# A hybrid state-space and attention layer: store waits moved to the first overwriting, casts moved into the scan, denominators behind the turned tile, and the rotary step in three operations

## The edit

Five things are changed. (1) The waits for the stores of `szb` and `UT` leave the head of the attention on ScalarE and VectorE, and stand at the first instruction that overwrites what is stored: ScalarE's third `PT` buffer, VectorE's `VA1` ones, and the sync engine's reload of `VA1`. (2) Of the eight cast transfers that were issued just ahead of the scan three stay; the other five (two parts of the third head pair's weights, `wza`, `wglu` and `wps`) go between scan steps, and those that already stood in the scan shift by some steps. (3) ScalarE evacuates the turned tile before it computes denominators. (4) The rotary step multiplies once by both factors into `rp` (two operations, for q and k) and adds once, where it had two pairs of multiplications and an addition. (5) The last head pair also copies its sums to SBUF (`num3`, f32) and multiplies once, as the other three do.

```diff
-    M.rp = [sb("rp%d" % i, at + 4352 + 512 * i, [128, 8, 16], F32) for i in range(2)]
+    M.rp = [sb("rp%d" % i, at + 4352 + 1024 * i, [128, 8, 2, 16], F32) for i in range(2)]
+    M.num3 = sb("num3", at + 4352, [128, 512], F32)
...  sync engine, v_orders
+            if hp == 1:
+                for i, n in enumerate((96, 80, 80)):
+                    Y.wait_ge(S("d_szb%d" % i), n)
...  GpSimd
-        for blk in range(5):
+        for blk in range(3):
             store_WA(2, blk)
-        w_in_cols(wza_d, 512, 512, "c_wa3")
-        rows(wglu_d, "w_glu", "c_late")
-        rows(wps_d, "w_proj_ssm", "c_late")
...
         for k in range(128):
-            if k % 8 == 4 and k < 44:
-                store_WA(3, k // 8)
+            if k in (3, 8):
+                store_WA(2, 3 + k // 8)
+            if k == 13:
+                w_in_cols(wza_d, 512, 512, "c_wa3")
+            if k in (19, 24, 29, 34, 39):
+                store_WA(3, (k - 19) // 5)
             if k == 44:
+                rows(wglu_d, "w_glu", "c_late")
+            if k == 50:
+                rows(wps_d, "w_proj_ssm", "c_late")
+            if k == 56:
                 rows(wpa_d, "w_proj_attn", "c_late")
-            if k in (52, 60, 68, 76):
-                i = (k - 52) // 8
+            if k in (62, 68, 74, 80):
+                i = (k - 62) // 6
...  TensorE, products
-                if 1 <= a <= 12:
+                if a:
                     T.wait_ge(S("numc"), 2 * a)
                     T.wait_ge(S("rden"), 3 * a - 1)
-                elif a:
-                    T.wait_ge(S("fin"), 12 + 2 * (a - 12))
...  ScalarE
-        for i, n in enumerate((96, 80, 80)):
-            A.wait_ge(S("d_szb%d" % i), n)
-        A.wait_ge(S("d_ut"), 16)
...
+                if hp < 3 and 3 <= t < 19:
+                    qk_evac(16 * (hp + 1) + t - 3)
                 if t >= 2 and GLIST[t - 2][0] == "F":
                     denominators(4 * hp + GLIST[t - 2][1])
-                if hp < 3 and 3 <= t < 19:
-                    qk_evac(16 * (hp + 1) + t - 3)
...
+                    elif q == 2:
+                        A.wait_ge(S("d_ut"), 16)
...  VectorE, rotate
             for k, (lo, hi) in enumerate(((0, 6), (6, 8))):
-                tt(rp[:, lo:hi, :], q[:, lo:hi, 0:16], M.rope[:, k, i, 1].unsqueeze(1).broadcast_to([128, hi - lo, 16]),
-                   ALU.mult).then_inc(S("rp"), 1)
-            V.wait_ge(S("rp"), 4 * n + 2)
-            for k, (lo, hi) in enumerate(((0, 6), (6, 8))):
-                tt(q[:, lo:hi, 0:16], q[:, lo:hi, 0:16], M.rope[:, k, i, 0].unsqueeze(1).broadcast_to([128, hi - lo, 16]),
-                   ALU.mult).then_inc(S("rp"), 1)
-            V.wait_ge(S("rp"), 4 * n + 4)
+                tt(rp[:, lo:hi], q[:, lo:hi, 0:16].unsqueeze(2).broadcast_to([128, hi - lo, 2, 16]),
+                   M.rope[:, k, i].unsqueeze(1).broadcast_to([128, hi - lo, 2, 16]), ALU.mult).then_inc(S("rp"), 1)
+            V.wait_ge(S("rp"), 2 * n + 2)
             qh = q[:, :, 0:16].rearrange("p b (h d) -> p b h d", h=2)
-            tt(qh, qh, rp[:].rearrange("p b (h d) -> p b h d", h=2)[:, :, ::-1, :], ALU.add).then_inc(S("rope"), 1)
+            tt(qh, rp[:, :, 0].rearrange("p b (h d) -> p b h d", h=2),
+               rp[:, :, 1].rearrange("p b (h d) -> p b h d", h=2)[:, :, ::-1, :], ALU.add).then_inc(S("rope"), 1)
...  VectorE, ahead of the attention
-        for i, n in enumerate((96, 80, 80)):
-            V.wait_ge(S("d_szb%d" % i), n)
...
-        V.wait_ge(S("d_ut"), 16)
...  VectorE, in the attention
                 if hp == 0 and t == 4:
+                    V.wait_ge(S("d_ut"), 16)
+                    for i, n in enumerate((96, 80, 80)):
+                        V.wait_ge(S("d_szb%d" % i), n)
...
-                if hp < 3 and t >= 1 and t <= NG and GLIST[t - 1][0] == "F":
+                if 1 <= t <= NG and GLIST[t - 1][0] == "F":
...
-                    if hp < 3:
-                        V.wait_ge(S("numc"), 2 * a + 2)
-                        tt(M.HB[hp][:, qsl], M.num[:], M.rden[:], ALU.mult).then_inc(S("fin"), 1)
-                        continue
-                    for hh in range(2):
-                        rows = slice(64 * hh, 64 * hh + 64)
-                        tt(M.HB[hp][rows, qsl], ps[6 + hh][rows, :], M.rden[rows, :], ALU.mult).then_inc(S("fin"), 1)
+                    V.wait_ge(S("numc"), 2 * a + 2)
+                    num = M.num if hp < 3 else M.num3
+                    tt(M.HB[hp][:, qsl], num[:], M.rden[:], ALU.mult).then_inc(S("fin"), 1)
```

More of the change, by code:

```diff
@@ L666, in gpsimd_program @@
         for k in range(128):
-            if k % 8 == 4 and k < 44:
-                store_WA(3, k // 8)
+            if k in (3, 8):
[4 more added lines that the diff above has]
+                store_WA(3, (k - 19) // 5)
             if k == 44:
+                rows(wglu_d, "w_glu", "c_late")
+            if k == 50:
+                rows(wps_d, "w_proj_ssm", "c_late")
+            if k == 56:
                 rows(wpa_d, "w_proj_attn", "c_late")
-            if k in (52, 60, 68, 76):
-                i = (k - 52) // 8
+            if k in (62, 68, 74, 80):
+                i = (k - 62) // 6
                 w_in_cols(wg_d[i], (4096, 5120, 4608, 5632)[i], 512, "c_late")
-            if k == 84:
+            if k == 86:
                 rows(wo_d, "w_out", "c_late")
@@ L972, in tensor_program @@
             elif m == 6:
-                T.wait_ge(S("fin"), 20)
+                T.wait_ge(S("numc"), 32)
+                T.wait_ge(S("rden"), 48)
             if kind in ("yf", "yb"):
@@ L1226, in denominators @@
             if a:
-                A.wait_ge(S("fin"), a if a < 12 else 12 + 2 * (a - 12))
+                A.wait_ge(S("fin"), a)
             else:
@@ L1511, in vector_program @@
                         V.wait_ge(S("fin"), a)
-                    else:
-                        V.wait_ge(S("d_ut"), 16)
+                    num = M.num if hp < 3 else M.num3
                     for hh in range(2):
                         rows = slice(64 * hh, 64 * hh + 64)
-                        V.tensor_copy(out=M.num[rows, :], in_=ps[6 + hh][rows, :]).then_inc(S("numc"), 1)
+                        V.tensor_copy(out=num[rows, :], in_=ps[6 + hh][rows, :]).then_inc(S("numc"), 1)
                 if t >= 2 and GLIST[t - 2][0] == "F":
@@ L1520, in vector_program @@
                     V.wait_ge(S("rden"), 3 * a + 3)
-                    if hp < 3:
-                        V.wait_ge(S("numc"), 2 * a + 2)
-                        tt(M.HB[hp][:, qsl], M.num[:], M.rden[:], ALU.mult).then_inc(S("fin"), 1)
-                        continue
-                    for hh in range(2):
-                        rows = slice(64 * hh, 64 * hh + 64)
-                        tt(M.HB[hp][rows, qsl], ps[6 + hh][rows, :], M.rden[rows, :], ALU.mult).then_inc(S("fin"), 1)
-        V.wait_ge(S("fin"), 20)
+                    V.wait_ge(S("numc"), 2 * a + 2)
+                    num = M.num if hp < 3 else M.num3
+                    tt(M.HB[hp][:, qsl], num[:], M.rden[:], ALU.mult).then_inc(S("fin"), 1)
+        V.wait_ge(S("fin"), 16)
         for m, (kind, n) in enumerate(LATE):
```

## The computation

```python
# x (8, 2048, 1024) f32; per item, w_in is 1024 x 6144
h = rms_norm(x, norm_w)
u_a, z_a, q, k, v, z_b, g = split(h @ w_in)
q = rope_partial(rms_norm(q, q_norm_w), pos)      # 3 patterns x 8 heads x 64; rotary on 16 of 64
k = rope_partial(rms_norm(k, k_norm_w), pos)      # 8 heads x 64
for (window, dilation) in ((128, 1), (512, 4), (2048, 16)):
    o, lse = dilated_band_attention(q[pattern], k, v, window, dilation)   # exp, band mask, / denominators
attn = sum over patterns of softmax(lse) * o
y_b = (attn * silu(z_b)) @ w_proj_attn
y_s = gelu(bidir_s5(u_a, ...))                    # two-way scan over 2048 tokens, 32 groups x 64 states
val, gate = split(y_s @ w_glu + b_glu)
y_a = (val * sigmoid(gate) * silu(z_a)) @ w_proj_ssm
x + (sigmoid(g_a) * y_a + sigmoid(g_b) * y_b) @ w_out
```

## The kernel as it stood

| | us |
|---|---|
| median of 3 runs (lowest, highest) | 845.38 (844.28, 846.43) |
| the profiled execution, its own time | 846.82 |
| span of its slowest core | 845.7 |
| spans of the 8 cores | 828.0 to 845.7 |
| busy of TensorE, VectorE, ScalarE, GpSimd in that span | 714.6, 498.9, 412.0, 478.9 |

### Profiler output for the unedited kernel

The page is one execution under the profiler, slowest core; times in us unless marked ns, Lnnn a source line. Parts: engine busy times, 40 slices in busy tenths (PEclk is TensorE's granted clock), DMA queues, the critical chain, the costliest instruction groups (busy, mean ns, idle before and its releaser), DMA issues.

```text
span 845.7 us, 18747 instructions; the slowest of 8 cores (828.0 to 845.7 us)
## 1 busy us (share of the span) xinstructions
PE 714.6 (84%) x5785; PEld 402.3 (48%) x5785; DVE 498.9 (59%) x1003; ACT 412.0 (49%) x838; POOL 478.9 (57%) x941
## 2 busy tenths in 40 slices
PE   0566789896798799889978987879998998998986
PEld 0534456443455565555544554637443443443432
DVE  1469879893489669967884643472833343342442
ACT  3579664673468657856773444544521121120220
POOL 2699999961999999999999999300000000000000
PEclk9999999998799799989997998999999999999999
DMA  8849654347961327355563292146800601403204
GB/s 190 220 139 165 80 69 113 119 73 95 135 93 15 76 33 107 59 112 81 91 142 124 85 197 93 51 137 190 297 1 0 186 14 50 151 1 98 102 1 149
DMA packets 108665, 87.47 MB, mean 103 GB/s; under 512 B 78336, under 2 KB 93016, under 8 KB 106712
## 3 DMA queue, kind: packets, MB, share of 16 engines
q1 hardware_dynamic: 80088, 65.27, 28.3%
q0 software_dynamic: 25504, 16.52, 15.8%
q10 hardware_dynamic: 2976, 4.49, 1.6%
HBM read 83.66 MB, written 33.54 MB: 139 GB/s over the span
## 4 chain that ended last, share of the span: by engine, by line
PE 63%; DVE 10%; ACT 9%; DMA 8%; issue 7%; SPq 3%; DVEq 0%; ACTq 0%
PE ps L308 63%; DMA szb_d<-szb 3%; SPq L352 2%; ACT PT L1251 2%; DVE xnb L1324 2%; DVE qbf L1318 1%; DMA zal<-za_d 1%; DVE HB L1318 1%; DMA xin<-x 1%; DMA szr<-szb_d 1%; DMA za_d<-zas 1%; ACT rden L1231 1%; ACT rden L1230 1%; DVE ps L1318 1%; DVE nst L1331 1%
## 5 line engine op out<-in xcount | busy, mean ns | idle before, releaser
L308 PE MATMUL ps<-WA,xnT 128*128 128x128 bf16 (+1 forms) x1024 | 162.1, 314 | 22.9 <-DVE qbf L1318 20.1
L308 PEld LDWEIGHTS ps<-WA,xnT 128*128 128x128 bf16 x1024 | 79.6, 102 | 95.5 <-issue 49.8
L308 PE MATMUL ps<-xnT,wg 128*128 128x512 bf16 x512 | 115.7, 379 | 0.1
L1311 ACT ACTIVATE sga<-ps,bias 128x512 f32<-128x512 f32 x32 | 22.0, 688 | 137.3 <-PE ps L308 137.1
L1318 DVE TENSOR_TENSOR PT<-PT,s_band 128x1024 bf16<-128x1024 bf16 (+2 forms) x64 | 56.3, 880 | 45.1 <-ACT PT L1251 44.8
L1251 ACT ACTIVATE PT<-ps 128x1024 bf16<-128x1024 f32 (+2 forms) x64 | 61.4, 959 | 40.6 <-PE ps L308 39.9
L308 PEld LDWEIGHTS ps<-xnT,wg 128*128 128x128 bf16 x512 | 50.0, 98 | 60.7 <-issue 0.5
L308 PE MATMUL ps<-QKT 64*128 64x128 bf16 (+3 forms) x624 | 49.7, 286 | 23.0 <-ACT PT L1251 9.1
L502 POOL TENSOR_TENSOR SX<-SUE,PRE 128x64 bf16<-128x64 f32 x127 | 68.8, 542 | 0.0
L308 PE MATMUL ps<-wo,mixT 128*128 128x512 bf16 x256 | 57.6, 387 | 10.7 <-DVE mixT L1318 10.7
L502 POOL TENSOR_TENSOR PRE<-M,NEWR 128x128 f32<-128x128 f32 x127 | 63.3, 498 | 0.0
(11 more groups left out here) (193 smaller groups left out, 1502.7 us busy)
## 6 DMA issues: line engine op xcount, KB each, us to landing
xin<-x SPq DMA_DIRECT2D x16, 512.0 KB, 8.0
xres<-x SPq DMA_DIRECT2D x16, 512.0 KB, 4.0
out<-xres SPq DMA_DIRECT2D x16, 512.0 KB, 4.8
VA<-vtok SPq DMA_DIRECT2D x64, 64.0 KB, 3.2
wg_d<-w_in POOLq DMA_DIRECT2D x4, 1024.0 KB, 8.6
za_d<-zas ACTq DMA_DIRECT2D x16, 256.0 KB, 2.1
zal<-za_d SPq DMA_DIRECT2D x16, 256.0 KB, 3.3
wg<-wg_d SPq DMA_DIRECT2D x4, 1024.0 KB, 12.6
```

What stands on the lines that cost most here:

```text
L308: return T.matmul(out, lhsT, rhs, start=start, stop=stop, skip_group_check=True)
L1311: A.activation(out=M.sga[n % 2][:], in_=pt[:], func=AF.Sigmoid, bias=M.bgate[:, k:k + 1]).then_inc(S(kind), 1)
```

## Expected

The prediction took TensorE to bound most of the kernel, except three places around the change. Its terms, 20 (head) + 8 (rotary step) + 4 (last head pair) - 2 (casts and loads) = 30 us, gave 815 us, range 804 to 827.

## Timing with the edit

The edit saved 1.2% of the run time.

The changed kernel takes 837.01 us in the median against 845.38 us before: 0.9879 of the time before, 95% interval 0.9852 to 0.9907. The forecast was 815 us, 804 to 827. It is faster by about 10 us, a third of what was forecast. The medians in this text include a few executions disturbed by a reduced clock, while the ratios leave them out.

What follows compares the result with a forecast made beforehand.

Steps and rivals of the forecast that it cites:

- The head, forecast at 20 us: Head of the attention: moved waits, a shorter earlier store and TensorE's start after the pause together gain 20 us.
- the 14.7 us store: Last store of `szb` before ScalarE's first exponential: with the waits moved, its 14.7 us go almost whole.
- an earlier store: Head of the attention, ScalarE's small buffer: with five casts later, 9.98 us shrinks to some 4; 4 us counted gained.
- TensorE's slow start: After the pause at the attention's head, 17.19 us for 152 matmuls: may give back 1 to 2 us.
- The rotary step, forecast at 8 us: Two operations fewer save 0.35 to 0.4 us per tile: 4 us in the first stage, 4 in the attention.
- The last head pair, forecast at 4 us: Last head pair: sums' banks free sooner and the turned tile evacuated first, a gain of 4 us.
- The forecast's rows: Last head pair: banks free after multiplications of 0.68 and 0.70 us before, after logarithms of 0.59 and 0.60 us now.
- The casts, forecast at a loss of 2 us: Casts in the scan lengthen it, and the late part waits for other loads; 2 us given back.
- the scan's slack as the way to a loss: Five more casts delay the scan beyond its slack, the late part waits: 850 us; slower given 0.02.

Runs made afterwards that it cites:

- rotary step alone: The kernel before with only the rotary step of three operations put in; 846.44 us, 1.0006 of the time before.
- waits and casts: The kernel before with the store waits moved and GpSimd's casts placed as in the changed kernel; 835.68 us, 0.9894 of the time before.
- all but casts: The changed kernel with GpSimd's casts back where they were before; 843.57 us, 0.9952 of the time before.
- changed, five-operation rotary: The changed kernel with the rotary step of five operations put back; 834.14 us, 0.9858 of the time before.

## Afterwards

### Why the prediction was wrong: the waits paid half, the rotary step nothing

**The main cause of the measured gain is the removed store waits ahead of the attention.** With those waits alone moved to the first overwriting, the kernel took 838.4 us, 0.9894 of the time before (0.9857 to 0.9932); the whole change gives 0.9879 (0.9852 to 0.9907). Everything else in the change adds up to nothing that can be measured. Two steps of the forecast failed: the store waits at the head were priced at almost their whole length, and the rotary step was priced without the contention of VectorE with GpSimd.

**The head, forecast at 20 us, gave about 10.** The forecast took the 14.7 us store that the chain showed on the slowest core, added 4 us for an earlier store on which ScalarE waited for its small buffer, and 1 to 2 us of TensorE's slow start. This last term came about: in some ten microseconds after the pause TensorE did 72 matmuls where it had done 64, about 1 us at 0.11 us each (an estimate from 152 matmuls in 17.19 us before and 199 in 21.27 us after). Three things were wrong with the rest. First, the end of the store was not the whole bound. ScalarE's first exponential went from 215.0 us to 204.5 on that core, 10.5 us, because the state work of VectorE ahead of it now sets it and ends at 202.6 us (in the median of the cores 2.2 us later than before). Second, the earlier store hardly shrank, 9.98 to 7.99 us on the chain, and ScalarE's wait for it from 4.7 to 2.8 us: the three casts that stay in front of the scan are issued at 183.4 us, just ahead of it, where the kernel before issued its first three at 181.6 us. Five later casts could not help a store at 184 us, and none of the 4 us arrived: VectorE's last state operation started at 201.2 us on that core before and at 202.3 us after. Third, the slowest core was taken for the kernel. The time of the first exponential differs from core to core, and with it what the stores cost:

| core | 0 | 1 | 2 | 3 | 4 | 5 | 6 | 7 |
|---|---|---|---|---|---|---|---|---|
| first exponential before, us | 206 | 216 | 215 | 212 | 212 | 206 | 212 | 215 |
| the same after | 203 | 205 | 200 | 204 | 203 | 201 | 203 | 204 |
| span before, us | 828.0 | 843.6 | 835.0 | 838.7 | 836.0 | 832.7 | 838.3 | 845.7 |
| span after | 828.1 | 830.2 | 827.6 | 834.7 | 829.2 | 824.1 | 828.9 | 836.0 |

On core 0 the first exponential moved least, by 3 us, and the core gained nothing. The rest follows only loosely, each column being one execution: core 5 moved by 5 us and gained 8.6. Two of the three cores that started at 215 us or later were the slowest two; once the stores no longer count, all cores start within 5 us of each other.

**The rotary step, forecast at 8 us, gave none.** The forecast priced three operations from rows of similar ones and got 0.35 to 0.4 us less per tile. The two wider products, 346 and 211 ns, would have allowed that: with the addition at its old 300 ns the work falls by 325 ns per tile, and 0.1 us of idle time goes with the second pair of products. The addition did not stay at its price: it took 300 ns with one input in PSUM (the memory that TensorE writes), and 578 ns in the mean once both inputs lay in SBUF (the core's working memory), up to 2.9 us. So five operations of 1182 ns became three of 1135 ns, 3 us of work over 64 tiles, and with 6.7 us less of idle time VectorE saved under 10 us where 24 were forecast. None of it reached the end. In the first stage, where half of the 8 us was counted, the last rotary addition started at 117.0 us in the median of the cores before, at 116.8 us in the change and at 117.4 us with the rotary step alone. What slows the addition is GpSimd. With the arithmetic of GpSimd's scan cut to one of 32 groups, the median of that addition in the attention fell from 408 to 300 ns, while in the first stage, where GpSimd works as before, it stayed at 778 ns. The waiting goes both ways: GpSimd's scan lasted 320.4 us before and 323.7 us with the rotary step alone, and 331.9 us in the change against 328.6 us with the old rotary step in it (medians of 8 cores). The rotary step alone made 1.0006 of the time before (0.9963 to 1.005), and the changed kernel with the old rotary step took 834.1 us, not slower than the change. The Trainium skill, page "SBUF — State Buffer", section "Who interferes with whom", states this: a VectorE instruction with two SBUF inputs contends with a GpSimd instruction that reads SBUF, as its second input comes through the read interface that both share, and one with at most one SBUF input, outside the modes in which VectorE uses two ports, does not. The traces agree on both sides: 299 to 2918 ns with two SBUF inputs, 298 to 300 ns in all 64 instances with one of them in PSUM.

**The last head pair, forecast at 4 us, was about right in its stretch, and did not reach the end.** The forecast said that copying the sums first frees TensorE's banks earlier. Core by core, the stretch from the last conv tile (VectorE's last evacuation of the convolution kernel) to the start of the late part (the state-space outputs and what follows) took 42.9 us before, 44.1 us with the waits alone and 40.5 us in the change (medians), 2.4 to 3.6 us less; in all three kernels with the new last head pair it lies at 40.1 to 40.7 us, in the four without at 42.9 to 44.1 us. (The forecast's rows came from two divisions, as the exponential just ahead of the multiplications at 516.66 us ran at 513.70 us and not at 499.35 us; the sizes are the same.) But the stretch just ahead of it, from the last exponential written to `PW` to the last conv tile, grew from 23.7 us to 29.1 us, as a store of the convolution kernel took 10.28 us on the slowest core's chain. DMA was busy there for 1.04 of its capacity by the profile's count (450 to 460 us), against 0.45 in the same ten microseconds before. Two large transfers come together there: the cast of `wo`, 2 MB, which GpSimd issues inside the scan, and the reload of `UT`, 2 MB, which the sync engine issues when the last head pair starts.

| kernel | cast of `wo` issued ahead of the reload of `UT`, us, 8 cores | stretch to the last conv tile, us, 8 cores |
|---|---|---|
| before | 16.6 to 30.0 | 23.3 to 24.8 |
| changed | -0.1 to 5.2 | 27.8 to 32.3 |
| waits alone | 1.4 to 16.9 | 23.3 to 28.2 |
| waits and casts | 6.7 to 12.1 | 23.6 to 29.0 |
| all but casts | -7.6 to 11.1 | 23.2 to 32.6 |
| changed, five-operation rotary | 6.4 to 10.6 | 23.9 to 26.2 |
| rotary step alone | 8.5 to 23.4 | 23.4 to 25.8 |

On all 15 cores of these 56 where the stretch took 27 us or more, the two were issued within 7.4 us of each other; where they were more than 8 us apart it took 25.8 us at most. The removed waits bring the reload forward and the longer scan pushes the cast back, until they meet. Some cores had them close and a short stretch all the same, and no run moves that cast alone, so the cause stays open.

**The casts, forecast at a loss of 2 us, were priced in the wrong place.** On top of the moved waits they change nothing (0.9894 in both runs). In the whole change they are needed: with the casts back ahead of the scan the kernel took 843.6 us against 837.0. On the slowest core of the kernel before GpSimd stood 12.4 and 12.2 us between the casts that it issues ahead of the scan; with them back, GpSimd alone is on the slowest core's chain from 198 to 549 us, the scan starts at 212.7 us instead of 202.7 in the median, lasts 329.5 us instead of the 321.4 us that it takes with the old rotary step, last head pair and order, and TensorE's second block of state-space outputs waits for its end near 548 us. The forecast did name the scan's slack as the way to a loss; it took the casts in the scan for the danger, and it was the casts ahead of it, with a scan made slower by VectorE.

The sum, then: 10 for 20 at the head, 0 for 8 in the rotary step, 2.4 to 3.6 for 4 in the last head pair, given back in the stretch ahead of it; 10 us for 30. What the new order of turned tile and denominators is worth by itself was not tried. Together with the new last head pair it lengthens the scan, from 324.9 us with the waits and casts alone to 328.6 us, and which of the two does so is open.

### What to carry to other kernels

Price an operation by where its inputs lie, not only by its shape: VectorE with two SBUF inputs beside a busy GpSimd can take twice its time and slows GpSimd as well, while an in-place step that keeps one input in PSUM stays at its price, so fewer operations may gain nothing. Read the length of a DMA wait on every core before counting it: on the slowest core it can be near the upper end, and what comes next behind the wait caps the gain. When one change shortens a path beside a long serial chain, look where that chain starts and what else slows it, because it becomes the bound.

### What the runs showed of the hardware that was not expected

- The same 128x128 f32 addition on VectorE took 299 to 2918 ns with both inputs in SBUF beside GpSimd, and 298 to 300 ns with one input in PSUM.
- GpSimd, issuing eight cast transfers in a row, stood 12.4 us ahead of the fourth and 12.2 us ahead of the eighth (8.2 and 14.6 us in the kernel with the waits alone), although it had nothing to wait for in the program; with three in front of the scan and the others every five to six steps it did not stand.
- A 30 KB store took 1.6 us in a quiet stretch and 10.3 us beside large casts and reloads.
